# Output gates of the late tokens moved from the heads' scans to behind the expert gather

## The chip, the cores and the metric

The kernel runs on one core of a Trainium2 chip. The metric is the device time of one launch in microseconds (us); the median of 3 runs before the change is 3926.62 us (3925.56 to 3928.87).

## The reference, cut to what matters

One step of a hybrid network with one layer. 128 context tokens and 1024 latent tokens, 1152 in all, 1024 features, everything in float32:

```python
h = rmsnorm(x, norm1) * (1.0 + sc1) + sh1
q, f_fw, f_bw, v, g, xr, xg, ga, gb = split(h @ w_in)      # 4 heads x 128 columns for the first seven
o = hgrn2_forward(q, 1-f_fw, v, log f_fw) + hgrn2_backward(q, 1-f_bw, v, log f_bw)   # chunks of 32, 4 heads
y_a = (rmsnorm(o, hg_norm) * silu(g)) @ w_branch_a
hr = rglru_forward(conv4(xr)) + rglru_backward(conv4(xr))
y_b = (hr * gelu(xg)) @ w_branch_b
x = x + g1 * ((sigmoid(ga) * y_a + sigmoid(gb) * y_b) @ w_out)
h = rmsnorm(x, norm2) * (1.0 + sc2) + sh2
qh = h @ pk_w_q                        # 8 heads; scores against 2 x 128 sub-keys, top 16 of each, top 16 of the sums
out = sum over the 8 x 16 chosen experts e of gate_e * gelu(h . u[e]) * v[e]
y = rmsnorm(x + g2 * out, norm_f)
```

The two output gates that the change moves are silu(g) and gelu(xg). The tables u and v stand side by side, so the row of one expert is 8 KB; each token needs 128 of them.

## The kernel before, in words

Five engines run programs written by hand, in order, and meet at semaphores. All big buffers lie in one SBUF tensor, the arena.

The front (lines 1330 to 1711 for the queues, TensorE and ScalarE, 1716 to 1941 for VectorE) makes the normed, modulated input hT, features on the partitions, and then works head by head (4 heads). A head has 7 weight blocks W_BLOCKS: two forget blocks B_FF and B_FB, B_Q, B_XR, B_V, and the two output gates B_G and B_XG. A unit is one block for one third of the tokens (384); it is 8 products of 128x128 weights with 128x384 input, which the profile shows as 16 matmul records. Units take turns in two PSUM banks (z_of); `z_bank` waits until the unit two before has been evicted by ScalarE with its activation. In a head TensorE first projects B_FF, B_Q, B_FB, B_XR and B_V (15 units); between them, behind the second unit, `turn_head` transposes the normed output of the head before. Then comes the scan: 18 steps over the 9 token tiles, forward and backward. In each step TensorE makes scores, fills in other work (`fill`, line 1509), makes outputs and the shares of the next state; ScalarE evicts the scores, VectorE masks them and updates four states. In steps 0 to 5 the fill is the LRU's gate products (`lru_gates`); in steps 6 to 17 it is half a unit of B_G or B_XG, 6 units in all. VectorE runs the LRU's own work in steps 12 to 17 (`lru`). At the end of a head VectorE norms, and multiplies the branch outputs by the gates that lie in oA and hB.

Then come the merge for the first 384 tokens ("early", 3 tiles of 128), modulation rows, mixing, the first norms and the first queries.

The back is a loop over 9 token tiles of 64 groups. A group is 2 slots, a slot one gather of 128 rows of 8 KB by GpSimd into a ring of 8 buffers. Per group VectorE makes the two dot products (line 1317), ScalarE the gelu, VectorE two diagonal matrices (`coef`, line 1197), TensorE 16 small products (`products`, line 798); these set v_used, on which the gather four groups later waits (line 631). Behind each group `Between.run` issues what has been dealt to that group: on TensorE the remaining early queries and scores (QUERY_AT), the merge of the 768 late tokens from group 35 on at 5 products a group (MERGE_AT, `merge_late`), their mixing from 117 on, then queries of the late tiles from LATE_AT on; on ScalarE and VectorE the evictions and the top-16 searches. All of it is at fixed group numbers. Weights for it come over SP's queue in the order of `stage_b_sp` (lines 505 to 552): query pieces of 1 MB (`piece`), merge weights of 1.5 MB (`merge_in`), scores of 256 KB (`score_in`), each behind the waits that free its place.

## Time and profile before

| | us |
|---|---|
| median of 3 runs | 3926.62 |
| profiled execution | 3930.68 |
| its span, first to last instruction | 3928.9 |
| TensorE busy | 2919.7 |
| VectorE busy | 2786.8 |
| ScalarE busy | 679.4 |
| GpSimd busy | 1322.8 |

Busy time is a union of an engine's instructions; a busy TensorE need not be at its peak. The loads of the gather queue make up 1208.03 of 1343.26 MB moved. The page's slices are 98 us long.

### The profile page before, as it was taken

To read this page: it belongs to the slowest core of one execution; us is meant where nothing else is said; L and a number is where in the kernel's file an instruction comes from. 1 tells how busy PE (TensorE), PEld (TensorE's weight loads), DVE (VectorE), ACT (ScalarE), POOL (GpSimd) and SP (SyncE) were. 2 spreads that over 40 slices of the span, in tenths; PEclk is the share of its full clock that TensorE was granted. 3 is DMA by queue.
4 is the path that set the end of the run, shared out by engine and by line. 5 is a ranking of instruction groups with operands and counts; after the bars stand their busy time and mean duration, and the time that the engine had idled before them with its cause. 6 is when DMAs were issued, how large, how long until landed. Compare 5 with 4: busy or idle time off the path is not lost.

```text
span 3928.9 us, 46427 instructions
## 1 busy us (share of the span) xinstructions
PE 2919.7 (74%) x16938; PEld 1323.1 (34%) x16938; DVE 2786.8 (71%) x6838; ACT 679.4 (17%) x1397; POOL 1322.8 (34%) x1174
## 2 busy tenths in 40 slices
PE   7999999988899997856666566556656666665555
PEld 4666665555444442222322222212212222221111
DVE  5644646766787786747888768877877886877555
ACT  3543542011122220000111111110111111101000
POOL 0000000023334443434444444444444444444443
PEclk9999999999899998978888878877878877887777
DMA  4001004579999999999999999999999999999998
GB/s 191 26 28 31 25 19 178 182 274 413 415 411 405 416 403 416 412 422 416 400 407 411 407 408 416 419 408 420 408 415 414 419 411 408 418 418 401 420 421 344
DMA packets 214040, 1343.26 MB, mean 342 GB/s; under 512 B 24722, under 2 KB 45714, under 8 KB 62898
## 3 DMA queue, kind: packets, MB, share of 16 engines
q0 software_dynamic: 165888, 1208.03, 74.8%
q1 hardware_dynamic: 46628, 129.65, 8.9%
q8 instruction: 133, 2.18, 0.2%
q10 hardware_dynamic: 1296, 2.62, 0.2%
q14 instruction: 95, 0.78, 0.0%
HBM read 1326.55 MB, written 13.67 MB: 341 GB/s over the span
## 4 chain that ended last, share of the span: by engine, by line
DMA 39%; PE 34%; DVE 12%; issue 10%; POOL 2%; ACT 1%; SPq 0%; POOLq 0%; DVEq 0%; ACTq 0%
DMA arena<-in_uv,mask_b 14%; DMA arena<-in_uv,ones 12%; PE ps L798 12%; DMA arena<-in_uv,mask_f 12%; PE ps L1484 10%; DVE arena L1317 4%; PE ps L663 3%; POOL arena L632 2%; PE ps L776 2%; DVE arena L1197 2%; PE ps L1478 2%; PE ps L694 1%; DVE arena L1157 1%; PE ps L1536 1%; DMA arena<-in_w_mod 1%
## 5 line engine op out<-in xcount | busy, mean ns | idle before, releaser
L798 PE MATMUL ps<-arena 64*64 64x512 f32 x9216 | 1446.5, 754 | 944.3 <-DVE arena L1197 924.4
L1317 DVE CUSTOM_DVE_ANT_0 arena<-arena 128x1024 f32<-128x1024 f32 x1152 | 1411.3, 1225 | 736.2 <-DMA arena<-in_uv,mask_b 285.1
L798 PEld LDWEIGHTS ps<-arena 64*64 64x64 f32 x9216 | 348.6, 156 | 1883.0 <-DVE arena L1197 1380.0
L632 POOL DMA_INDIRECT arena<-in_uv,ones x384 | 441.0, 1148 | 620.2 <-PE ps L798 485.3
L632 POOL DMA_INDIRECT arena<-in_uv,mask_f x384 | 445.4, 1160 | 582.4 <-PE ps L798 497.6
L632 POOL DMA_INDIRECT arena<-in_uv,mask_b x384 | 430.8, 1122 | 586.8 <-PE ps L798 502.2
L992 ACT ACTIVATE arena<-arena 128x2 f32<-128x2 f32 x576 | 117.1, 203 | 2642.0 <-DVE arena L1317 2641.8
L1484 PE MATMUL ps<-arena 128*128 128x384 f32 x1152 | 382.8, 488 | 1.8 <-DVE arena L1778 1.8
L1197 DVE TENSOR_SCALAR arena<-arena 128x64 f32<-128x64 f32 x1152 | 307.9, 310 | 0.4 <-ACT arena L992 0.3
L776 PE MATMUL ps<-arena 128*128 128x384 f32 x768 | 269.4, 498 | 0.0
L614 POOL IOTA arena<- 128x16 f32 x1 | 0.1, 145 | 789.3 <-PE ps L676 789.3
L1484 PEld LDWEIGHTS ps<-arena 128*128 128x128 f32 x1152 | 215.3, 191 | 141.7 <-issue 3.4
L741 PEld LDWEIGHTS ps<-arena 128*128 128x128 f32 x1536 | 185.5, 198 | 88.8 <-issue 88.8
L741 PE MATMUL ps<-arena 128*128 128x128 f32 x1536 | 203.9, 288 | 1.2 <-DMA arena<-in_w_q 1.2
L776 PEld LDWEIGHTS ps<-arena 128*128 128x128 f32 x768 | 140.2, 191 | 145.9 <-issue 65.0
L1911 DVE SCALAR_TENSOR_TENSOR arena<-arena,dec,ps 128x128 f32<-128x128 f32 x272 | 94.6, 348 | 84.0 <-PE ps L1536 73.6
L694 PE MATMUL ps<-arena 128*128 128x512 f32 x288 | 134.7, 610 | 2.7 <-issue 2.7
L663 PE MATMUL ps<-arena 128*128 128x384 f32 x384 | 126.2, 488 | 1.6 <-DVE arena L1940 1.1
L1317 DVE DVE_READ_ACCUMULATOR2_ANT arena<- 128x1 f32 x1152 | 94.9, 82 | 0.0
L727 PEld LDWEIGHTS ps<-arena 128*128 128x128 f32 x768 | 87.9, 192 | 10.7 <-issue 10.7
L663 PEld LDWEIGHTS ps<-arena 128*128 128x128 f32 x384 | 72.2, 190 | 56.6 <-issue 6.8
L727 PE MATMUL ps<-arena 128*128 128x128 f32 x768 | 90.6, 277 | 0.0
(216 smaller groups left out, 2360.5 us busy)
## 6 DMA issues: line engine op xcount, KB each, us to landing
arena<-in_w_mg SPq DMA_DIRECT2D x16, 1536.0 KB, 21.1
arena<-in_w_in SPq DMA_DIRECT2D x28, 512.0 KB, 3.4
arena<-in_w_mod SPq DMA_DIRECT2D x8, 1792.0 KB
arena<-in_w_mod SPq DMA_DIRECT2D x4, 2048.0 KB, 23.1
arena<-in_w_out SPq DMA_DIRECT2D x2, 4096.0 KB, 16.9
arena<-in_w_q SPq DMA_DIRECT2D x8, 1024.0 KB, 15.4
arena<-in_w_q SPq DMA_DIRECT2D x4, 2048.0 KB, 36.5
arena<-in_uv,ones POOLq DMA_INDIRECT x384, 10.6
```

The lines of the kernel that those rows point to most:

```text
L632: nc.gpsimd.indirect_dma_start(out=RG[n % RING], out_offset=None, in_=uv, in_offset=bass.IndirectOffsetOnAxis(ap=EIDX[t % 3][:, s:s + 1], ...
L663: mm = nc.tensor.matmul(PS[:, 4 * (1 - u) + g, 0:TA], WMG[u][:, w0 + k, :], act_in[:, k, 0:TA], start=(k == 0), stop=(k == nk - 1))
L694: mm = nc.tensor.matmul(PS[:, bank, :], MG[:, k, t * P:(t + 1) * P], wo[:, k, n * 512:(n + 1) * 512], start=(k == 0), stop=(k == KD - 1))
L727: mm = nc.tensor.matmul(PS[:, 4, half * PIECE + c * P:half * PIECE + (c + 1) * P], WQP[buf][:, k, c], H2TA[t][:, k, :], start=(k == 0), st ...
L741: mm = nc.tensor.matmul(PS[:, 4, c * P:(c + 1) * P], WQ[:, k, (i * 4 + c) * P:(i * 4 + c + 1) * P], H2T[:, k, :], start=(k == 0), stop=(k ...
L776: mm = nc.tensor.matmul(PS[:, 4 + g, 0:CH], WMB(j % 2, m), act_in[:, k, sl], start=(k == 0), stop=(k == nk - 1))
L798: mm = nc.tensor.matmul(PS[c * HALF:(c + 1) * HALF, 2 * r + n, :], DG[rows, s, :], RG[s][rows, D + n * 512:D + (n + 1) * 512], start=(g == ...
L992: A(GEL[:, sl], PRE[:, sl], ACT.Gelu_apprx_tanh).then_inc(gel_r, 1)
L1197: v.tensor_scalar(DG[:, s, :], halves, GEL[:, s:s + 1], GATE[t % 3][:, g * GRP + k:g * GRP + k + 1], ALU.mult, ALU.mult).then_inc(diag_r, 1)
L1317: ins = v.tensor_tensor_reduce(u, u, h2, 1.0, 0.0, ALU.mult, ALU.add, PRE[:, s % RING:s % RING + 1])
L1484: mm = nc.tensor.matmul(z, w[:, k, :], hT[:, k, n * CH:(n + 1) * CH], start=(k == 0), stop=(k == KD - 1))
L1911: ins = v.scalar_tensor_tensor(out=to, in0=st, scalar=dec[:, d, c:c + 1], in1=share(j), op0=ALU.mult, op1=ALU.add)
```

## The change

In heads 0 to 2 the scan projects B_G and B_XG for the first third of the tokens only (`scan_units`); the first block of the next head, B_FF, takes three more units of the scan, and that head's own projections begin with B_Q. `part_of` deals these 40 products: 3 in steps 6 to 9, 2 in 10 and 11, 4 in 12 to 17. Head 3 keeps its six units in the scan, and head 0 its B_FF in front. Units are numbered by a table (`Z_NUMBER`, `z_done`) in place of a formula. At the end of heads 0 to 2 VectorE gates the first third of the tokens and stores the other two thirds ungated.

Behind the gathers the 12 left-out units (3 heads, 2 gates, 2 thirds) are made up by `put_off`: 96 products at 4 a group in groups 21 to 30 and 5 a group in 31 to 42; ScalarE evicts each unit with silu or gelu one group after its end, VectorE multiplies it into oA or hB one group later. Their weights are loaded again on SP's queue, two loads of 512 KB for each head, into places that held query pieces. The merge of the late tokens starts at group 43 instead of 35, mixing at 125 instead of 117, and the fronts of tiles 3 and 4 later by 8 and 12 groups. SP's loads in the back stand in a new order around this.

```diff
@@ -66,7 +66,7 @@
 NB = len(W_BLOCKS)
-ZC = B_END * NCH
+PUT_OFF = HEADS - 1
 TI = 2 * TILES
...
@@ -106,17 +106,48 @@
 QUERY_AT = lambda n: 1 + 3 * (n - 2)
-MERGE_AT, MERGE_STEP = 35, 5
-MIX_AT, MIX_STEP = 117, 3
+PUT_AT, PUT_STEP, PUT_STEP_LATE = (21, 31), 4, 5
+MERGE_AT, MERGE_STEP = 43, 5
+MIX_AT, MIX_STEP = 125, 3
 EARLY_TOP_AT = {(0, 0): None, (0, 1): 0, (0, 2): 18, (0, 3): 27, (1, 0): 37, (1, 1): 47, (1, 2): 65, (1, 3): 78,
                 (2, 0): 90, (2, 1): 100, (2, 2): 110, (2, 3): 129}
-LATE_AT = {3: 2 * GROUPS + 24}
+LATE_AT = {3: 2 * GROUPS + 32, 4: 3 * GROUPS + 12}
 LATE_GAP = {3: 10}
-def late_chunk(c):
-    return (B_G, B_XG)[c // NCH], c % NCH
+def scan_units(h):
+    if h < PUT_OFF:
+        return [(h, B_G, 0), (h, B_XG, 0)] + [(h + 1, B_FF, n) for n in range(NCH)]
+    return [(h, b, n) for b in (B_G, B_XG) for n in range(NCH)]
+def part_of(h, it):
+    quota = lambda n: 4 if h == PUT_OFF or n >= LRU_STEP + 1 else 3 if n < GATE_STEPS + 4 else 2
+    first = sum(quota(n) for n in range(GATE_STEPS, it))
+    return first, first + quota(it)
+assert all(part_of(h, TI - 1)[1] == len(scan_units(h)) * KD for h in range(HEADS))
+def z_numbers():
+    order = [(0, B_FF, n) for n in range(NCH)]
+    for h in range(HEADS):
+        order += [(h, b, n) for b in range(B_Q, B_G) for n in range(NCH)]
+        order += scan_units(h)
+    return {u: c for c, u in enumerate(order)}
+Z_NUMBER = z_numbers()
+Z_ALL = len(Z_NUMBER)
+def z_done(h, b):
+    return 1 + max(c for (hh, bb, n), c in Z_NUMBER.items() if (hh, bb) == (h, b))
...
@@ -247,7 +278,7 @@
     def z_of(h, b, n):
-        return PS[:, (h * ZC + b * NCH + n) % 2, 0:CH]
+        return PS[:, Z_NUMBER[h, b, n] % 2, 0:CH]
...
@@ -305,6 +336,9 @@
     PIECE_IN = (2, 3, 0, 1, 4, 2, 3, 0)
+    PUT_IN = [MG[:, :, TA + n * PIECE:TA + (n + 1) * PIECE] for n in (1, 2, 0)]
+    PUT_W = lambda d, kind, k: PUT_IN[d][:, kind * 4 + k // 2, (k % 2) * P:(k % 2 + 1) * P]
+    PUT_TMP = AR[:, A_SIG:A_SIG + CH]
     KEYS_IN = strips[:, 8:16, 0:PIECE]
...
@@ -410,6 +447,18 @@
+    def put_group(n):
+        first, then = PUT_AT
+        early = PUT_STEP * (then - first)
+        return first + n // PUT_STEP if n < early else then + (n - early) // PUT_STEP_LATE
+    def put_unit(u):
+        d, r = divmod(u, 4)
+        return d, r // 2, 1 + r % 2
+    PUT_UNITS = 4 * PUT_OFF
     def mix_group(n):
...
@@ -520,36 +569,45 @@
         piece(6)
+        def put_off(d, queries):
+            sp.wait_ge(q_r, queries)
+            for kind, b in enumerate((B_G, B_XG)):
+                sp.dma_start(PUT_IN[d][:, kind * 4:kind * 4 + 4],
+                             w_in[d, W_BLOCKS.index(b)].rearrange("p (r k) c -> p r (k c)", k=2)).then_inc(l_put[d], 16)
         sp.wait_ge(q_r, 7)
         piece(7)
+        put_off(0, 7)
+        put_off(1, 10)
         score_in(1, 0)
+        put_off(2, len(QUERY_ORDER))
         sp.wait_ge(q_r, len(QUERY_ORDER))
...
         score_in(1, 1)
+        score_in(1, 2)
         merge_in(2)
-        score_in(1, 2)
         merge_in(3)
-        merge_in(4)
         sp.wait_ge(dots, GROUPS)
         sp.dma_start(H2[0], h2_d).then_inc(l_h2, 16)
-        score_in(1, 3)
         sp.wait_ge(sum_r, 1)
         sp.dma_start(in_strips(sum_d[0]), YA).then_inc(sum_st, 16)
+        score_in(1, 3)
+        merge_in(4)
+        score_in(2, 0)
         merge_in(5)
-        score_in(2, 0)
         merge_in(6)
...
         score_in(2, 2)
+        score_in(2, 3)
         sp.wait_ge(mg_ready, KD + 2 * KD)
...
         sp.dma_start(KEYS, keys).then_inc(l_wq, 16)
-        score_in(2, 3)
         for t in range(EARLY, TILES):
...
@@ -758,6 +816,22 @@
+        def put_off(n):
+            u, k = divmod(n, KD)
+            d, kind, part = put_unit(u)
+            bank = (5, 7)[u % 2]
+            if k == 0:
+                pe.wait_ge(l_put[d], l_put0 + 32)
+                if u >= 2:
+                    pe.wait_ge(put_e, put_e0 + u - 1)
+                elif u == 1:
+                    pe.wait_ge(h2t_e, EARLY)
+            mm = nc.tensor.matmul(PS[:, bank, 0:CH], PUT_W(d, kind, k), hT[:, k, part * CH:(part + 1) * CH],
+                                  start=(k == 0), stop=(k == KD - 1))
+            if k == KD - 1:
+                mm.then_inc(put_r, 1)
         def merge_late(n):
...
@@ -770,7 +844,9 @@
                 if k == 0 and c == 0:
-                    pe.wait_ge((q_e, mg_sig, sc_e, h2t_e)[g], (12, KD, 12, EARLY)[g])
+                    pe.wait_ge((q_e, put_e, put_m, put_m)[g], (12, put_e0 + PUT_UNITS, put_m0 + PUT_UNITS, put_m0 + PUT_UNITS)[g])
+                    if g == 2:
+                        pe.wait_ge(sc_e, 12)
                 elif k == 0:
...
@@ -829,6 +905,8 @@
             b.at(QUERY_AT(n) + 3, lambda n=n, i=i: score(n, i))
+        for n in range(PUT_UNITS * KD):
+            b.at(put_group(n), lambda n=n: put_off(n))
         for n in range(2 * KD * 24):
...
@@ -911,8 +989,17 @@
+        def put_off(u):
+            kind = put_unit(u)[1]
+            act.wait_ge(put_r, u + 1)
+            if u:
+                act.wait_ge(put_m, put_m0 + u)
+            A(PUT_TMP, PS[:, (5, 7)[u % 2], 0:CH], (ACT.Silu, ACT.Gelu_apprx_tanh)[kind]).then_inc(put_e, 1)
         def merge_late(c):
             act.wait_ge(mg_gates, c + 1)
+            if c == 0:
+                act.wait_ge(put_m, put_m0 + PUT_UNITS)
             if c < 2:
...
@@ -969,6 +1056,8 @@
             b.at(at + 5, lambda n=n: scores_out(n))
+        for u in range(PUT_UNITS):
+            b.at(put_group(u * KD + KD - 1) + 1, lambda u=u: put_off(u))
         for c in range(2 * KD):
...
@@ -1040,6 +1129,12 @@
+        def put_off(u):
+            d, kind, part = put_unit(u)
+            dve.wait_ge(put_e, put_e0 + u + 1)
+            to = (oA, hB)[kind][:, d, part * CH:(part + 1) * CH]
+            v.tensor_tensor(to, to, PUT_TMP, ALU.mult).then_inc(put_m, 1)
         def merge_late(c):
...
@@ -1280,6 +1375,8 @@
                     b.at(top_at(t, i) + n, step)
+        for u in range(PUT_UNITS):
+            b.at(put_group(u * KD + KD - 1) + 2, lambda u=u: put_off(u))
         for c in range(2 * KD):
...
@@ -1479,17 +1579,17 @@
                     for k in ks:
-                        if h == 0 and b == B_FF:
+                        if hz == 0 and b == B_FF:
                             pe.wait_ge(h_ready, n * KD + k + 1)
...
-            for b in (B_FF, B_Q, B_FB, B_XR, B_V):
+            for b in (B_FF, B_Q, B_FB, B_XR, B_V)[min(h, 1):]:
                 for n in range(NCH):
-                    project(b, n)
-                    if h and b == B_FF and n == 1:
+                    project(h, b, n)
+                    if h and b == B_Q and n == 1:
                         turn_head(h - 1)
...
@@ -1511,8 +1611,8 @@
                 else:
-                    c, part = divmod(it - GATE_STEPS, 2)
-                    project(*late_chunk(c), range(part * KD // 2, (part + 1) * KD // 2))
+                    for n in range(*part_of(h, it)):
+                        project(*scan_units(h)[n // KD], (n % KD,))
...
@@ -1601,15 +1701,16 @@
         for h in range(HEADS):
-            def evac(b, n, out, func, in_=None, **kw):
-                act.wait_ge(z_ready, h * ZC + b * NCH + n + 1)
-                return A(out, z_of(h, b, n) if in_ is None else in_, func, **kw)
+            def evac(b, n, out, func, in_=None, hz=h, **kw):
+                act.wait_ge(z_ready, Z_NUMBER[hz, b, n] + 1)
+                return A(out, z_of(hz, b, n) if in_ is None else in_, func, **kw)
...
-            block_out(B_FF, SG[0], ACT.Sigmoid)
+            if h == 0:
+                block_out(B_FF, SG[0], ACT.Sigmoid)
...
@@ -1669,15 +1770,21 @@
                         ins.then_inc(z_free, 1)
-                elif (it - GATE_STEPS) % 2:
-                    b, n = late_chunk((it - GATE_STEPS) // 2)
-                    out, func = ((oA, ACT.Silu), (hB, ACT.Gelu_apprx_tanh))[b == B_XG]
-                    evac(b, n, out[:, h, n * CH:(n + 1) * CH], func).then_inc(z_free, 1)
+                    return
+                lo, hi = part_of(h, it)
+                for c in range(lo // KD, hi // KD):
+                    hz, b, n = scan_units(h)[c]
+                    sl = slice(n * CH, (n + 1) * CH)
+                    if b == B_FF:
+                        evac(b, n, SG[0][:, sl], ACT.Sigmoid, hz=hz).then_inc(z_free, 1)
+                    else:
+                        out, func = ((oA, ACT.Silu), (hB, ACT.Gelu_apprx_tanh))[b == B_XG]
+                        evac(b, n, out[:, h, sl], func).then_inc(z_free, 1)
...
                 if it == GATE_STEPS:
-                    act.wait_ge(z_free, h * ZC + B_G * NCH)
+                    act.wait_ge(z_free, z_done(h, B_G - 1))
                     for d in range(2):
...
@@ -1927,18 +2034,26 @@
-            dve.wait_ge(z_free, (h + 1) * ZC)
+            dve.wait_ge(z_free, z_done(h, B_XG))
             hc = hB[:, h, 0:N_CTX]
...
             hl = hB[:, h, N_CTX:T].rearrange("p (r c) -> p r c", c=GRID_W)
-            v.tensor_tensor(hl, hl, I[0][:, N_CTX:T].rearrange("p (c r) -> p r c", r=GRID_H),
-                            ALU.mult).then_inc(lru_done, 1)
+            il = I[0][:, N_CTX:T].rearrange("p (c r) -> p r c", r=GRID_H)
+            gated = (TA - N_CTX) // GRID_W if h < PUT_OFF else GRID_H
+            ins = v.tensor_tensor(hl[:, 0:gated], hl[:, 0:gated], il[:, 0:gated], ALU.mult)
+            if h < PUT_OFF:
+                ins = v.tensor_copy(hl[:, gated:], il[:, gated:])
+            ins.then_inc(lru_done, 1)
...
                 oc = oA[:, h, n * CH:(n + 1) * CH]
-                v.scalar_tensor_tensor(out=oc, in0=turned(n), scalar=pr[:, h, P_HN:P_HN + 1], in1=oc,
-                                       op0=ALU.mult, op1=ALU.mult).then_inc(hg_done, 1)
+                if n and h < PUT_OFF:
+                    ins = v.tensor_scalar(oc, turned(n), pr[:, h, P_HN:P_HN + 1], None, ALU.mult)
+                else:
+                    ins = v.scalar_tensor_tensor(out=oc, in0=turned(n), scalar=pr[:, h, P_HN:P_HN + 1], in1=oc,
+                                                 op0=ALU.mult, op1=ALU.mult)
+                ins.then_inc(hg_done, 1)
         stage_b_dve(dve)
...
```

The remaining lines of the diff replace the old unit formula by `z_done` in waits, name the new semaphores (put_r is new, the others are reused) and take out an unused one.

## Rows read from the trace of the kernel before

**Rows 1.** The page's busy tenths in 40 equal slices of the span.

```profile
PE   7999999988899997856666566556656666665555
...
DMA  4001004579999999999999999999999999999998
```

**Rows 2.** Stage table: stretch, its length, busy us (instructions) by engine, granted clock, DMA share, GB/s.

```profile
191.80:271.00 79.20, 79.20 (x349) 53.53 (x345) 31.64 (x38) 26.86 (x39) 0.00 (x0) 1.00 0.12 37
...
974.80:1026.60 51.80, 45.76 (x377) 30.61 (x380) 43.52 (x128) 8.39 (x20) 22.84 (x18) 0.97 1.01 417
1026.60:1098.10 71.50, 56.58 (x284) 22.70 (x276) 54.13 (x155) 10.45 (x21) 26.97 (x26) 0.88 1.02 415
1098.10:1476.00 377.90, 361.45 (x1763) 157.99 (x1763) 300.19 (x814) 80.99 (x145) 154.91 (x136) 1.00 1.01 408
3717.60:3797.10 79.50, 43.99 (x260) 10.12 (x256) 46.81 (x96) 3.25 (x16) 34.99 (x33) 0.79 1.01 421
```

**Rows 3.** Chain of waits in order of time, heads 1 and 2: start us, us, what.

```profile
203.33 51.60 PE ps L1484 x160
...
278.89 0.48 PE ps L1536 x8
...
282.05 0.48 PE ps L1536 x8
...
308.76 2.58 PE ps L1484 x8
312.83 2.58 PE ps L1484 x8
...
351.66 51.60 PE ps L1484 x160
```

**Rows 4.** VectorE's instructions in order of time, head 1: start us, us, what.

```profile
196.22 1.91 DVE L1934 TENSOR_TENSOR arena<-arena 128x1024 f32<-128x1024 f32 x1
202.72 1.67 DVE L1940 SCALAR_TENSOR_TENSOR arena<-ps,pr,arena 128x384 f32<-128x384 f32 x3 [4.58 <-PE ps L1455]
209.06 0.88 DVE L1802 TENSOR_SCALAR arena<-arena,ps_ 128x1152 f32<-128x1152 f32 x1 [4.68 <-ACT arena L1606]
...
315.50 1.35 DVE L1867 SCALAR_TENSOR_TENSOR arena<-arena 128x1152 f32<-128x1152 f32 x1
```

**Rows 5.** ScalarE's instructions in order of time, scan step 8 of head 1.

```profile
301.04 1.28 ACT L1686 ACT_TABLE_LOAD   x1
302.34 2.22 ACT L1686 ACTIVATE arena<-arena 128x1152 f32<-128x1152 f32 x2
```

**Rows 6.** Waits of TensorE from 974.8 to 1026.6: us in total, times, longest.

```profile
PE ps L798 <- DVE arena L1197: 6.0, 3, 3.0
```

**Rows 7.** TensorE's instructions in order of time, groups 21, 34, 36 and 37.

```profile
974.81 1.95 PE L798 MATMUL ps<-arena 64*64 64x512 f32 x16
...
1045.05 3.69 PE L798 MATMUL ps<-arena 64*64 64x512 f32 x16 [3.30 <-DVE arena L1197]
...
1058.80 1.95 PE L798 MATMUL ps<-arena 64*64 64x512 f32 x16
1060.67 3.49 PE L776 MATMUL ps<-arena 128*128 128x384 f32 x10
1064.10 1.95 PE L798 MATMUL ps<-arena 64*64 64x512 f32 x16
```

**Rows 8.** DMA issues from 889 to 890, then 940 to 942: KB each, us to landing.

```profile
arena<-in_w_q SPq DMA_DIRECT2D x1, 1024.0 KB, 48.3
...
arena<-in_w_q SPq DMA_DIRECT2D x1, 1024.0 KB, 27.3
arena<-in_uv,ones POOLq DMA_INDIRECT x1, 12.5
```

**Rows 9.** SP's DMA issues in order of time, from 940 to 942.

```profile
940.85 0.54 SPq L481 DMA_DIRECT2D arena<-in_w_q  x1
```

**Rows 10.** GpSimd's instructions in order of time: the first gather.

```profile
837.90 1.09 POOL L632 DMA_INDIRECT arena<-in_uv,ones  x1 [41.45 <-DVE arena L1176]
```

More of the change, by code:

```diff
@@ L214, in build @@
     tanh_w = sem("tanh_written")
-    t_ready, w1_ready = sem("modT_ready"), sem("w1_ready")
+    t_ready = sem("modT_ready")
     sq_a = sem("squares_added")
@@ L364, in build @@
     sum_d = nc.dram_tensor("sum_scratch", (EARLY, P, D), F32).ap()
+    l_put, put_e, put_m = l_x, sq_r, sq_a
+    l_put0, put_e0, put_m0 = 16, KD, KD
+    put_r = sem("put_off_ready")
     l_wm = [sem("l_wm0"), sem("l_wm1")]
@@ L658, in merge_early @@
                 if j == 1 and g == 0:
-                    pe.wait_ge(z_free, HEADS * ZC)
+                    pe.wait_ge(z_free, Z_ALL)
                 if g == 3 and j:
@@ L1370, in _ @@
             for b in range(NB):
-                sp.wait_ge(z_ready, h * ZC + (W_BLOCKS[b] + 1) * NCH)
+                sp.wait_ge(z_ready, z_done(h, W_BLOCKS[b]))
                 if not last:
@@ L1459, in z_bank, with bank_of, project @@
             def z_bank(b, n):
-                c = h * ZC + b * NCH + n
+                return bank_of(h, b, n)
+            def bank_of(hz, b, n):
+                c = Z_NUMBER[hz, b, n]
                 if c >= 2:
                     pe.wait_ge(z_free, c - 1)
-                return z_of(h, b, n)
-            def project(b, n, ks=range(KD)):
+                return z_of(hz, b, n)
+            def project(hz, b, n, ks=range(KD)):
                 if ks[0] == 0:
-                    pe.wait_ge(l_w[W_BLOCKS.index(b)], h * 16 + 16)
-                    z_bank(b, n)
-                z = z_of(h, b, n)
+                    pe.wait_ge(l_w[W_BLOCKS.index(b)], hz * 16 + 16)
+                    bank_of(hz, b, n)
+                z = z_of(hz, b, n)
                 w = W[:, W_BLOCKS.index(b)]
@@ L1555, in outputs @@
                 mm.then_inc(o_r, 1)
-            pe.wait_ge(z_free, h * ZC + (B_V + 1) * NCH)
+            pe.wait_ge(z_free, z_done(h, B_V))
             pe.wait_ge(l_s0, h * 16 + 16)
@@ L1800, in forget @@
             def forget(d):
-                dve.wait_ge(z_free, h * ZC + NCH * ((B_FF, B_FB)[d] + 1))
+                dve.wait_ge(z_free, z_done(h, (B_FF, B_FB)[d]))
                 ch(v.tensor_scalar(SG[d], SG[d], ps_[:, h, 26 + d:27 + d], ps_[:, h, 24 + d:25 + d],
@@ L1826, in keys_ @@
                 if d == 0:
-                    dve.wait_ge(z_free, h * ZC + NCH * (B_Q + 1))
+                    dve.wait_ge(z_free, z_done(h, B_Q))
                 v.tensor_tensor(QD[d], QD[d], Q, ALU.mult)
@@ L1841, in _ @@
             ch(last)
-            dve.wait_ge(z_free, h * ZC + NCH * (B_XR + 1))
+            dve.wait_ge(z_free, z_done(h, B_XR))
             for j in range(4):
```

## The prediction

> **What bounds the kernel now.** I read the page's slices first. TensorE stands at 8 or 9 tenths in slices 2 to 15 while the DMA engines are nearly idle in 2 to 6; from slice 10 on they stand at 9, and TensorE falls to 5 to 8 from 16 on [rows 1]. So there are two regimes: a front (up to some 860 us) bound by TensorE and a back bound by the gathers. Next the stage table: head 1's projections keep TensorE busy for all of their 79.2 us; groups of the gather loop without filler move 421 GB/s and take 79.5 us for 16, which is 4.97 us a group [rows 2]. (A group is two gathered slots; groups 0 to 63 are token tile 0.) Then the chain of waits over head 1, where nearly every step is a matmul [rows 3]. What TensorE does not do in front of the first gather moves the whole back forward; what is added in the back costs nothing while a group of TensorE stays under a group of gathers, and bytes always cost.
>
> The sum is made against the profiled execution: 3930.68 us, of which 3928.9 span and 1.8 around it. It lies 4.1 over the median 3926.62; I subtract differences from the median.
>
> **Front: the forget block leaves the projection phase.** Heads 1 to 3 no longer start with three B_FF units. Ten units of eight products (two records each, x160) take 51.60 us, so a product takes 0.645 and a unit 5.16 [rows 3]. Gain: 3 units, 15.5 us a head. What was beside it: VectorE's end of the previous head (until about 204.4) and its first forget step at 209.06, which waited 4.68 us for the last B_FF eviction [rows 4]. That eviction now is long done, so the step starts some 4 us earlier, ahead of need. The transposes of the old head move behind the second B_Q unit, at the same distance from the head's start. From B_FB on everything keeps its distance from TensorE. The weights' loads are asked for in the same order and a whole head ahead. I cost all of that at nothing; if VectorE were late, the 4.68 us that it waited would be lost first.
>
> **Front: the scan of heads 0 to 2.** Steps 6 to 17 carried 4 products each and were 4.07 us apart (308.76 to 312.83) [rows 3], with TensorE busy throughout. Now steps 6 to 9 carry 3, steps 10 and 11 carry 2, the rest 4. Four steps gain 0.645 each, 2.6. Steps with little filler are 3.16 apart (278.89 to 282.05), the chain of states [rows 3]; so two steps gain 0.91 each, 1.8. Sum 4.4. Against it: ScalarE at step 8 now evicts B_G between the tanh and the square roots: a table load of 1.28 more and an eviction of 0.5 in front of the square roots' 3.5 us (1.28 + 2.22) [rows 5], about 6 us in a step of 3.4. Its next eviction for the scan is due only behind the next filler, so some 0.3 us shows. I take 4.2; the bounds are 0 (ScalarE sets these steps) and 5.2 (eight products). Steps 12 to 17 stay: they keep their four products, and VectorE has its LRU operations of 1.35 us there [rows 4]. At the head's end the gating product of 1.91 us becomes a short product and a copy, and two of three operations of 0.56 us lose an operand [rows 4]: nothing either way.
>
> Front: 3 x (15.5 + 4.2) = 59 us, bounds 46 and 62.
>
> **Back: 96 products of 0.686 us come behind the gathers.** A group with five fillers is 5.30 us from product to product (1058.80 to 1064.10), the group's own products 1.87 of it; (5.30 - 1.87)/5 = 0.686 [rows 7]. Sum 66 us. They are dealt at 4 into groups 21 to 30 and at 5 into 31 to 42.
>
> Groups 21 to 30 hold the last query projections already. They took 51.8 us with TensorE busy 45.8 [rows 2]; its waits for VectorE there were 6.0 [rows 6]. With 40 x 0.686 = 27.4 more TensorE needs 73.2: here it, and not the gathers, sets the pace, 21.4 us longer.
>
> Groups 31 to 42 took 71.5 us [rows 2], because merge weights landed and some groups ran at half clock [rows 7]. TensorE now needs 12 x 5.30 and a 1.2 us score, 65 us. By bytes, 24 slots of 1.05 MB are 25.2 MB, and 415 GB/s over 71.5 us say 4.5 MB beside them: 70 us at 421 GB/s, less what moved while TensorE held the ring back. I take 68, 3.5 shorter; bounds 65 and 74.
>
> Merging, W_out's load, mixing and the late fronts follow eight groups later, in the same proportions. Until group 180 eight more groups are at 5.30 in place of 4.97: 2.6 us. In the merge stretch TensorE is busy for 361 of 378 us [rows 2], so this isn't free. The pairs of tile 3 end at group 181 where their gathers are issued from 188: covered; if they slipped by seven groups the gathers would wait. In SP's queue the score loads still come before the group that reads them; merge loads pass some score loads, and each has eight groups or more.
>
> **Back: three more megabytes on SP's queue.** Six loads of 512 KB, 3.1 MB, 7.5 us at 421 GB/s. The first third costs its 2.5 us in the groups 15 to 20; the others lie where TensorE sets the pace or stand in the 68.
>
> More matters when the first one lands. SP issues it behind the last query piece, which went out at 940.85 [rows 9], when group 14's queries were done; TensorE wants it behind group 21's products, at 976.7 (974.81 + 1.9) [rows 7]. The piece alone landed after 27.3 us; of two megabytes issued together at 889 the second took 48.3 [rows 8]. So the first gate block lands near 989, 12 us late. TensorE runs in order: behind that wait stand all products, which free the ring's slots, and so the gathers. A gather lands 12.5 us after its issue [rows 8], five slots' worth, so what is in flight drains in these 12 us; the load then gets the engines to itself. I take 11, bounds 0 and 14. TensorE then starts cold: after such gaps products took 3.69 in place of 1.95 [rows 7]; 2 us, bounds 0 and 5. The second block has six groups of over 7 us, the third about 31 us against 27.3 and a score load ahead of it: 0 to 4 more, at the edge.
>
> The Trainium skill's page DMA: Bandwidth & Descriptors (Queues, rings and completion order) says that each DMA engine goes round between the queues with work, a packet at a time. With runs of 1 KB beside gathered rows of 8 KB it would give SP a ninth of 421 GB/s, an estimate of 22 us a megabyte; the trace agrees (48.3 - 27.3 = 21). By it the load quickens as soon as the gathers run dry, which would bring the stall down toward 10, and the sum by a microsecond.
>
> VectorE's 12 added products (0.56 each [rows 4]) and ScalarE's 12 evictions (0.5 each, half of them with two table loads) lie two groups behind TensorE, which is the late one there; at nothing.
>
> **Sum.** Back: 2.5 + 11 + 2 + 21.4 - 3.5 + 2.6 = 36. Front: -59. Net -23 to -26, as the ring's slack of a group or less hides some; I take -25: 3926.6 - 25 = 3901 (median).
>
> **Rivals.**
> A. The load is in time, or its stall lies under work that waits anyway: back 23, net -36, 3890. For it: the ring holds up to four groups that TensorE can still work off, and 415 GB/s leave a transfer little to lose by order. Against: TensorE is in order, so the wait stops those groups too, and the 48.3 [rows 8]. 0.17.
> B. The scan gives nothing, since ScalarE and VectorE set it: front 46, net about -11, 3916. Against: TensorE is busy without a gap there. 0.11.
> C. Slower. TensorE is the bound of all of the back's first 120 groups, not only of groups 21 to 30: nothing of the 66 us finds a gap, and stall, cold start and load come on top: 66 + 13 = 79 against 59, 3946. It decides at the first group after 43 that runs later, against its gathers, than the same merge group before. For it: 361 of 378 us busy in the merge stretch. Against: the DMA engines are at 1.0 there too [rows 2], and 31 to 42 had 15 idle us. It turns slower once less than 20 of the 79 hide. 0.06.
> The Trainium skill's page TensorE: Matmul & The Clock Gate (Part 1: The HAM clock gate) says that the throttled clock is the default and activity releases it; by that a TensorE kept waiting could stay at 1.2 GHz and fall into C. The rows show half speed at 1045 and full speed at 1059 [rows 7].
> D. The moved blocks do not shorten the front, because another wait takes TensorE's place at the head's start: front under 40, time within 0.2% of before. 0.06.
>
> **Numbers.** Forecast 0.60 (its own range 3892 to 3909), A 0.17, B 0.11, C 0.06, D 0.06. The range takes in A and B: 3884 to 3917. A measurement of this kernel can tell 0.2%, 7.9 us, from no change: faster 0.87 (forecast, A, most of B), same 0.07, slower 0.06.
>
> **What would show it.** From head 1 on a head takes 128.6 us in place of 148.3 (203.33 to 351.66 [rows 3]); the first gather is issued near 779 in place of 838 [rows 10]. Before the first of the new products TensorE waits about 11 us for a load; groups 21 to 30 take some 84 us with TensorE at 9 tenths and the DMA engines below 9; from group 180 on the loop takes what it took. Wrong would be: a first gather later than 792, or groups 21 to 42 together longer than 165 us or shorter than 130.

## The result, and the profile after

The changed kernel takes 3907.23 us (median of 5 runs, 3901.11 to 3908.20) against 3926.62 (5 runs, 3925.56 to 3933.55): ratio 0.9941, 95% interval 0.9927 to 0.9955, so it is faster by 0.6%. Its profiled execution took 3907.51 us (span 3905.8), 23.2 less than the profiled one of before.

The page of after, busy tenths in 40 slices:

```profile
PE   7999999978999997866666666666656656665555
...
DMA  4011006498999999999999999999999999999998
```

The gathers start earlier: what stood in slice 10 of before [rows 1] stands in slice 9. Next to it stands an 8 in the DMA row that before did not have.

The chain of waits of after over head 1 and the start of head 2 (start us, us, what):

```profile
200.05 36.12 PE ps L1584 x112
236.18 16.09 PE ps L1578 x144
...
317.72 10.52 PE ps L1584 x32
328.24 0.98 PE ps L1552 x9
329.22 15.80 PE ps L1584 x49
```

A head takes 329.22 - 200.05 = 129.17 us; it took 148.33 [rows 3]. At its start stand 112 records in place of 160.

The stage table of after (stretch, its length, busy us and instructions of PE, PEld, DVE, ACT and POOL, the share of TensorE's full clock that was granted, DMA share, GB/s) for the groups 21 to 30 and 31 to 42:

```profile
922.10:1005.70 83.60, 72.55 (x457) 44.58 (x456) 48.41 (x141) 16.60 (x29) 25.26 (x20) 0.94 0.77 293
1005.70:1074.10 68.40, 62.44 (x315) 27.35 (x314) 52.92 (x148) 18.63 (x31) 26.46 (x24) 1.00 1.02 414
```

Against 51.8 and 71.5 us at a DMA share of 1.01 and 1.02 [rows 2]: in groups 21 to 30 the DMA engines, full before, stand idle for a quarter. That is the 8 of the page's slice.

TensorE's wait in that stretch (us in total, times, longest), and its instructions behind it:

```profile
PE ps L830 <- DMA arena<-in_w_in: 11.1, 1, 11.1
```

```profile
935.13 4.65 PE L830 MATMUL ps<-arena 128*128 128x384 f32 x8 [11.05 <-DMA arena<-in_w_in]
...
946.15 2.75 PE L830 MATMUL ps<-arena 128*128 128x384 f32 x8
```

The first four new products wait 11.05 us for their weights and then take 4.65 us where the next four take 2.75: 1.9 us of cold start (the granted clock is 0.60 from 935.1 to 939.7 and 1.00 from there to 946.1). The load was issued at 888.24 behind the last query piece (SP's issues in order of time):

```profile
887.65 0.54 SPq L530 DMA_DIRECT2D arena<-in_w_q  x1
888.24 67.56 SPq L575 DMA_DIRECT2D arena<-in_w_in  x4
```

935.13 - 888.24 = 46.9 us to the end of the wait, where the second of two megabytes had taken 48.3 [rows 8]. Up to 1500 us TensorE waits for no other gate load.

What moved on the DMA engines from 878 to 1000, in 40 slices of 3.05 us:

```profile
GB/s 418 417 416 406 381 345 425 405 415 421 419 405 411 415 419 417 422 417 278 30 5 56 395 236 0 304 325 374 423 422 419 316 379 317 40 344 347 381 349 158
```

The wait runs from 924 to 935, and for nearly all of it the engines are full, nearly all of it with gathers (4.26 of the 4.50 MB moved). They run dry from 935 to 945, after it: the gathers' places come free only when TensorE works again. The price of the wait is paid one ring later.

By the ends of the groups' products, in us (the time from the first gather to the end of group 0's products, 22.1 in both, is left out):

| stretch | before | after | difference |
|---|---|---|---|
| start to merge | 637.3 | 580.2 | -57.1 |
| merge to first gather | 200.6 | 202.3 | +1.7 |
| groups 0 to 20 | 116.8 | 119.4 | +2.6 |
| groups 21 to 30 | 51.8 | 83.6 | +31.8 |
| groups 31 to 42 | 71.5 | 68.4 | -3.1 |
| groups 43 to 179 | 785.8 | 787.8 | +2.0 |
| groups 180 to 574 | 2030.2 | 2029.5 | -0.7 |

### The profile page after: what moved, and what is told of

Read it like the earlier page. It is cut to its first block, busy times and chain, and to the rows that moved or that the text cites. A ratio compares the mean times of both kernels' runs of the same rounds, so it can differ in the third digit from the quotient of the medians.

```text
span 3905.8 us, 46464 instructions
## 1 busy us (share of the span) xinstructions
PE 2920.8 (75%) x16938; PEld 1318.2 (34%) x16938; DVE 2788.6 (71%) x6853; ACT 687.2 (18%) x1404; POOL 1315.2 (34%) x1174
## 4 chain that ended last, share of the span: by engine, by line
DMA 37%; PE 35%; DVE 13%; issue 10%; POOL 2%; ACT 1%; SPq 0%; POOLq 0%; DVEq 0%; ACTq 0%
DMA arena<-in_uv,mask_b 13%; PE ps L874 12%; DMA arena<-in_uv,mask_f 12%; DMA arena<-in_uv,ones 10%; PE ps L1584 7%; DVE arena L1414 4%; PE ps L852 3%; PE ps L721 3%; POOL arena L690 2%; DVE arena L1292 2%; PE ps L1578 2%; PE ps L752 1%; PE ps L785 1%; DMA arena<-in_w_in 1%; PE ps L830 1%
## 5 line engine op out<-in xcount | busy, mean ns | idle before, releaser
L690 POOL DMA_INDIRECT arena<-in_uv,mask_f x384 | 433.1, 1128 | 597.0 <-PE ps L874 505.4
L1584 PE MATMUL ps<-arena 128*128 128x384 f32 x960 | 322.5, 491 | 1.8 <-DVE arena L1885 1.8
L852 PE MATMUL ps<-arena 128*128 128x384 f32 x768 | 268.5, 497 | 0.0
L1584 PEld LDWEIGHTS ps<-arena 128*128 128x128 f32 x960 | 179.6, 192 | 117.1 <-issue 4.0
L799 PEld LDWEIGHTS ps<-arena 128*128 128x128 f32 x1536 | 186.3, 198 | 89.3 <-issue 89.3
L799 PE MATMUL ps<-arena 128*128 128x128 f32 x1536 | 204.6, 288 | 0.2 <-DMA arena<-in_w_q 0.2
L852 PEld LDWEIGHTS ps<-arena 128*128 128x128 f32 x768 | 139.7, 190 | 144.7 <-issue 63.3
L2018 DVE SCALAR_TENSOR_TENSOR arena<-arena,dec,ps 128x128 f32<-128x128 f32 x272 | 94.6, 348 | 68.0 <-PE ps L1636 59.2
L721 PE MATMUL ps<-arena 128*128 128x384 f32 x384 | 126.2, 488 | 1.6 <-DVE arena L2054 1.1
L721 PEld LDWEIGHTS ps<-arena 128*128 128x128 f32 x384 | 72.2, 190 | 56.6 <-issue 6.8
L785 PEld LDWEIGHTS ps<-arena 128*128 128x128 f32 x768 | 87.7, 192 | 10.5 <-issue 10.5
## 6 DMA issues: line engine op xcount, KB each, us to landing
arena<-in_w_q SPq DMA_DIRECT2D x8, 1024.0 KB, 15.5
```

Of the source, the lines that this page charges most:

```text
L690: nc.gpsimd.indirect_dma_start(out=RG[n % RING], out_offset=None, in_=uv, in_offset=bass.IndirectOffsetOnAxis(ap=EIDX[t % 3][:, s:s + 1], ...
L721: mm = nc.tensor.matmul(PS[:, 4 * (1 - u) + g, 0:TA], WMG[u][:, w0 + k, :], act_in[:, k, 0:TA], start=(k == 0), stop=(k == nk - 1))
L785: mm = nc.tensor.matmul(PS[:, 4, half * PIECE + c * P:half * PIECE + (c + 1) * P], WQP[buf][:, k, c], H2TA[t][:, k, :], start=(k == 0), st ...
L799: mm = nc.tensor.matmul(PS[:, 4, c * P:(c + 1) * P], WQ[:, k, (i * 4 + c) * P:(i * 4 + c + 1) * P], H2T[:, k, :], start=(k == 0), stop=(k ...
L852: mm = nc.tensor.matmul(PS[:, 4 + g, 0:CH], WMB(j % 2, m), act_in[:, k, sl], start=(k == 0), stop=(k == nk - 1))
L1584: mm = nc.tensor.matmul(z, w[:, k, :], hT[:, k, n * CH:(n + 1) * CH], start=(k == 0), stop=(k == KD - 1))
```

## Experiments

Ratios are to the kernel before, run beside each; its median lay between 3926.6 and 3932.3, so kernels are compared by their ratios and not by their medians. The last two columns are read from one profiled execution each. "0 to 179" is the time from the products of group 0 to those of group 180; it was 1025.9 before and is 1059.2 after.

| kernel | median us | ratio, 95% | groups 21 to 30 | 0 to 179 |
|---|---|---|---|---|
| front alone | 3878.38 | 0.9866 (0.9851 to 0.9881) | 50.3 | 1025.9 |
| loads alone | 3885.13 | 0.9889 (0.9873 to 0.9904) | 56.4 | 1034.4 |
| products alone | 3887.64 | 0.9882 (0.9865 to 0.9900) | 70.7 | 1043.6 |
| first load left out | 3887.90 | 0.9895 (0.9880 to 0.9910) | 70.7 | 1043.3 |
| load on ScalarE's queue | 3893.14 | 0.9901 (0.9884 to 0.9917) | 70.7 | 1046.6 |
| later and thinner | 3893.72 | 0.9908 (0.9895 to 0.9922) | 61.4 | 1047.8 |
| the same, loads ordered | 3884.85 | 0.9889 (0.9873 to 0.9906) | 60.5 | 1037.0 |
| only free groups | 3887.96 | 0.9885 (0.9867 to 0.9903) | 54.5 | 1040.2 |
| forget block back in front | 3958.11 | 1.0072 (1.0055 to 1.0089) | 77.6 | 1057.1 |
| old load order | 3905.93 | 0.9941 (0.9925 to 0.9958) | 84.1 | 1063.9 |

**Front alone.** The front and the shift of the merge by eight groups stay; loads, products, evictions and multiplications of the put-off gates go.

```diff
-        put_off(0, 7)
-        put_off(1, 10)
...
-        put_off(2, len(QUERY_ORDER))
...
-        for n in range(PUT_UNITS * KD):
-            b.at(put_group(n), lambda n=n: put_off(n))
...
```

> The new front and the eight groups' shift of merge, mixing and late fronts stay; the 96 products behind the gathers, their loads, evictions and multiplies are left out (the late tokens of heads 0 to 2 go ungated). Theory (the back pays for TensorE's overload in groups 21 to 30 and for the wait for the first load): the front's 55 us stay and the shift costs 0 to 3: 3873 us, 3869 to 3878, groups 21 to 30 near 52 us. Rival (the shift itself is what costs): 3890 or more, with groups 21 to 30 near 52 as well and the loss behind group 43.

Its stage table, groups 21 to 30 and 31 to 42:

```profile
922.00:972.40 50.40, 45.85 (x377) 30.15 (x380) 42.68 (x124) 8.24 (x19) 21.36 (x18) 0.97 1.01 414
972.40:1042.80 70.40, 37.85 (x212) 9.46 (x208) 52.70 (x152) 5.72 (x16) 29.33 (x26) 0.70 1.02 415
```

Groups 0 to 179 take what they took before, to the tenth, so the shift costs nothing that can be measured there. The first gather is issued 55.1 us earlier, and the ratio says 52.6 us of 3929 (46.8 to 58.5): as far as this can tell, the front's gain reaches the end whole. The median is 0.4 above the range expected; groups 180 to 574 took 2034.9 in this execution, 4.7 more than before, where the other kernels took 2027.4 to 2030.2; no run explains it.

**Loads alone.** As the last, with the six loads issued and not read.

> As the one before, but the six loads of 512 KB are issued; nobody waits for them or reads them. Theory: 3.1 MB more at 420 GB/s, 5 to 8 us over the run without them: 3880 us. Rival (loads in runs of 1 KB disturb the gathers far beyond their bytes and make up most of the back's 33 us): 3893 or more.

0 to 179 is 8.5 us longer than with the front alone; the medians differ by 6.8, and the intervals of the two ratios overlap. Groups 21 to 42 take 56.4 + 74.3 = 130.7 us at a DMA share of 1.02: the DMA engines are full, and the loads cost about their bytes. The rival's 3893 or more did not come.

**First load left out.** Only head 0's two loads and the wait for them go; the products stay.

```diff
-        put_off(0, 7)
...
-                pe.wait_ge(l_put[d], l_put0 + 32)
+                if d:
+                    pe.wait_ge(l_put[d], l_put0 + 32)
```

> The changed kernel, but head 0's two gate loads and the wait for them are left out (its products read what lies in that place). Theory: the 11 us of waiting, 2 us of cold clock and 2.5 us of bytes go: 3892 us (3888 to 3895), groups 21 to 30 at 71 us in place of 84. Rival (TensorE would have been late there in any case, or gives the time back in groups 31 to 42): 3901 to 3907, with groups 31 to 42 longer by what 21 to 30 gain.

Groups 21 to 30 fall from 83.6 to 70.7. That is wait and cold start, 12.9 us. Groups 31 to 42 give none of it back (68.1 against 68.4), so the rival falls; the median is 0.1 below the theory's range.

**Products alone.** All six loads and the waits for them go.

```diff
-        put_off(0, 7)
-        put_off(1, 10)
...
-        put_off(2, len(QUERY_ORDER))
...
-                pe.wait_ge(l_put[d], l_put0 + 32)
```

> The changed kernel, with the six gate loads and their waits left out (the products read what lies in the places). Theory (the overload of groups 21 to 30 is TensorE's own): they take 70 to 71 us, as without the first load alone, and the total falls by the wait, the cold clock and 7.5 us of bytes, 20 to 22 us: 3887 us (3882 to 3891). Rival (part of the overload comes from the loads beside it): groups 21 to 30 take 65 us or less.

Its stage table, groups 21 to 30:

```profile
917.30:988.00 70.70, 70.70 (x461) 43.67 (x460) 46.53 (x137) 16.51 (x28) 24.71 (x20) 1.00 0.85 319
```

70.70 busy of 70.70 at full clock: TensorE's work alone sets this length, and the DMA engines are idle beside it for part of the time (share 0.85). Over 0 to 179 the products cost 17.7. With four of the six loads beside them (the run above) it was 17.4: where TensorE sets the pace, bytes hide. So of the change's 33.3 the first load makes 15.9, of which 12.9 are in groups 21 to 30; the 3.4 in groups 0 to 20 are not told from scatter, since that stretch took 116.0 to 121.9 over all these kernels, with and without loads in it.

**Load on ScalarE's queue.** Head 0's loads go out at group 16 on ScalarE's DMA queue instead of behind the piece on SP's.

```diff
-        put_off(0, 7)
...
+        def put_in():
+            for kind, bl in enumerate((B_G, B_XG)):
+                act.dma_start(PUT_IN[0][:, kind * 4:kind * 4 + 4],
+                              w_in[0, W_BLOCKS.index(bl)].rearrange("p (r k) c -> p r (k c)", k=2)).then_inc(l_put[0], 16)
...
+            if n == 6:
+                b.at(at + 3, lambda: put_in())
```

> Complete. The changed kernel, with head 0's two gate loads issued from ScalarE's queue at group 16 in place of SP's at group 14. Theory (the load is late because it stands behind a query piece in one queue, and each queue gets its own share beside the gathers): it lands 20 to 28 us after its issue, near group 21; the wait of 11 us shrinks to 0 to 4, and 8 to 13 us go: 3897 (3893 to 3901). Rival (everything but the gathers shares one small part of the engines): it lands 35 us or more after its issue, the wait stays at 8 us or more: 3904 to 3910.

Stage table, groups 15 to 20 and 21 to 30:

```profile
885.00:923.30 38.30, 32.67 (x242) 21.81 (x240) 24.83 (x74) 3.37 (x11) 14.71 (x12) 0.87 1.02 409
923.30:994.00 70.70, 70.70 (x457) 43.64 (x456) 46.31 (x137) 16.52 (x28) 24.93 (x20) 1.00 0.89 337
```

Issued at 886.2, the load is there at group 21: the wait is gone. What the queues of SP (q1, the query piece) and of ScalarE (q10, the load) moved from 892 to 910 (packets, MB, share of the engines):

```profile
q1 hardware_dynamic: 800, 0.82, 13.2%
q10 hardware_dynamic: 801, 0.80, 12.7%
```

On SP's queue the load stood behind the piece; beside it, it moves as fast as the piece from the start. The Trainium skill says on its page DMA: Bandwidth & Descriptors (Queues, rings and completion order) that an engine goes round between the queues that have work; this run agrees, with 800 and 801 packets. Groups 15 to 20 take 38.3 against 34.6, but they took 36.9 with no gate load at all (products alone), so what the load's bytes cost there is not settled.

**Later and thinner.** 2 products a group in 23 to 30, and all that follows four groups later.

```diff
-PUT_AT, PUT_STEP, PUT_STEP_LATE = (21, 31), 4, 5
-MERGE_AT, MERGE_STEP = 43, 5
-MIX_AT, MIX_STEP = 125, 3
+PUT_AT, PUT_STEP, PUT_STEP_LATE = (23, 31), 2, 5
+MERGE_AT, MERGE_STEP = 47, 5
+MIX_AT, MIX_STEP = 129, 3
...
-LATE_AT = {3: 2 * GROUPS + 32, 4: 3 * GROUPS + 12}
+LATE_AT = {3: 2 * GROUPS + 36, 4: 3 * GROUPS + 16}
```

> Complete. The products start at group 23 and go at 2 a group up to group 30, the rest at 5 a group in 31 to 46; merge, mixing and late fronts four groups later still. Theory (overload of groups 21 to 30): TensorE needs 46 + 16 x 0.69 = 57 us in groups 21 to 30, the wait shrinks to 0 to 3 us because it is asked 12 us later, four more groups at 5.3 cost 1.3: 25 us less than the changed kernel, 3882 (3877 to 3889). Rival (the sum of TensorE's work up to the end of the merge is what counts, not where it stands): 3900 to 3910.

A miss: 3893.72 against 3877 to 3889. It is faster than the change all the same (the intervals of the ratios do not meet). Groups 21 to 30 went to 61.4, but groups 99 and 109, in the merge stretch, took 11.8 and 11.3 us. VectorE's wait there, and SP's issues in the same kernel:

```profile
DVE arena L1185 <- DMA arena<-score_scratch: 12.7, 2, 6.6
```

```profile
1335.78 0.54 SPq L566 DMA_DIRECT2D arena<-in_w_mg  x1
1336.42 0.60 SPq L561 DMA_DIRECT2D arena<-score_scratch  x1
1396.00 0.55 SPq L566 DMA_DIRECT2D arena<-in_w_mg  x1
1396.65 36.92 SPq L561 DMA_DIRECT2D arena<-score_scratch  x2
```

Score loads stand behind 1.5 MB of merge weights whose place comes free four groups later than in the change; VectorE reads the scores at an unchanged group.

**The same, loads ordered.** Two score loads go ahead of the merge loads that held them.

```diff
-        merge_in(6)
         score_in(2, 1)
-        merge_in(7)
+        merge_in(6)
         score_in(2, 2)
+        merge_in(7)
```

> Complete. As later and thinner, with the score loads (2,1) and (2,2) asked for ahead of the merge loads 6 and 7. In that kernel groups 99 and 109 took 11.8 and 11.3 us in place of 5.3, VectorE waiting 12.7 us for these two scores. Theory (they landed late because they stood behind a merge load of 1.5 MB on SP's queue): both groups go back to 5.3 to 5.6, 10 to 12 us less: 3883 us (3879 to 3888). Rival (merge loads then land late instead, or the gathers give the time back): 3890 to 3895.

Its stage table, groups 21 to 30 and 31 to 42:

```profile
919.80:980.30 60.50, 56.68 (x409) 35.31 (x408) 47.62 (x138) 12.79 (x24) 22.65 (x20) 0.97 1.02 410
980.30:1051.50 71.20, 65.04 (x321) 28.86 (x320) 53.41 (x149) 18.62 (x31) 26.88 (x26) 1.00 1.02 413
```

131.7 us at full DMA engines, where loads alone took 130.7: hardly anything but bytes is left of the cost here. VectorE no longer waits for scores. Groups 99 and 109 take 6.0 and 6.1, but the two behind each still take 7.0 to 7.7; groups 43 to 179 are 8.5 shorter than without the order, where 10 to 12 were expected. By its ratio this kernel is faster than the one before and than the change (the intervals do not meet), and it is 21 us below the kernel with the old load order, run beside it, which is as fast as the change. The ratio does not tell it from later and thinner (the intervals overlap); the trace does.

**Only free groups.** 3 products in groups 24, 27 and 30 alone, the rest from 31 on, merge from 49.

```diff
...
-        first, then = PUT_AT
-        early = PUT_STEP * (then - first)
-        return first + n // PUT_STEP if n < early else then + (n - early) // PUT_STEP_LATE
+        return (24, 27, 30)[n // 3] if n < 9 else 31 + (n - 9) // PUT_STEP_LATE
...
```

> Complete. As later, thinner and ordered, but up to group 30 only groups 24, 27 and 30, which hold no half query, get products, 3 each; the other 87 go at 5 a group from 31; merge from 49, mixing from 131, score loads ahead of merge loads. Theory (what is left of the overload sets groups 21 to 30, 60.5 us in that kernel): TensorE needs 46 + 9 x 0.69 = 52, groups 21 to 30 take 52 to 56 and two more groups are at 5.3: 4 to 8 us less than that kernel, 3879 (3875 to 3883). Rival (the gathers already set the pace of the whole there, and what is won is given back up to group 49): 3883 to 3888.

A miss, in the rival's range: groups 21 to 30 went from 60.5 to 54.5 and groups 31 to 42 from 71.2 to 73.9, still at full DMA engines. Groups 0 to 20, where the two kernels are alike, took 121.9 against 116.3. From group 0 to 42 it comes to 250.2 against 248.0, and loads alone took 249.1: the three do the same bytes in the same time. That bears out the rival, that the gathers set the pace of the whole; 0.9885 is not told from 0.9889.

**Forget block back in front.** Each head projects its own B_FF again; the scans of heads 0 to 2 carry two products in steps 6 to 13 and none after.

```diff
-        return [(h, B_G, 0), (h, B_XG, 0)] + [(h + 1, B_FF, n) for n in range(NCH)]
+        return [(h, B_G, 0), (h, B_XG, 0)]
...
-    quota = lambda n: 4 if h == PUT_OFF or n >= LRU_STEP + 1 else 3 if n < GATE_STEPS + 4 else 2
+    quota = lambda n: 4 if h == PUT_OFF else 2 if n < GATE_STEPS + 8 else 0
...
-            for b in (B_FF, B_Q, B_FB, B_XR, B_V)[min(h, 1):]:
+            for b in (B_FF, B_Q, B_FB, B_XR, B_V):
...
```

> Complete. The changed kernel, but every head projects its own forget block in front again; the scans of heads 0 to 2 carry only the two gate units, 2 products a step in steps 6 to 13 and none in 14 to 17. Theory (with so little filler the scan is set by the states' chain, 3.16 us a step, and by VectorE's LRU work in steps 12 to 17, near 4.1): the heads lose 15.5 us in front and win 1 to 4 in the scan: 3 x 12 to 3 x 14.5 more than the changed kernel, 3946 us (3940 to 3952), slower than before. Rival (TensorE's work sets the scan, step by step): 24 products less give the 15.5 us back in the scan: 3905 to 3915.

Slower than before (0.7%), by more than was expected. Its chain over the end of head 1:

```profile
200.36 51.60 PE ps L1584 x160
...
307.82 1.28 DVE arena L1973
...
314.24 2.58 DVE arena L1982 x2
...
332.71 12.47 PE ps L1584 x32
345.17 0.98 PE ps L1552 x9
346.16 23.87 PE ps L1584 x74
```

The head's period is 346.16 - 200.36 = 145.8 us, 16.6 more than in the change. Taking 24 of 40 products out of a scan saves 0.8 us of it, where I expected 1 to 4, since VectorE's LRU work is then on the chain: the block dealt into the scan is all but free there, and costs its full 15.5 us in front. The products behind this emptier scan took 12.47 us where after's took 10.52, at a granted clock of 0.85 against 1.00. These 2 us a head my estimate did not have at all.

**Old load order.** SP issues all other loads as before.

```diff
-        score_in(1, 2)
         merge_in(2)
+        score_in(1, 2)
         merge_in(3)
+        merge_in(4)
...
```

> Complete. The changed kernel with SP's merge, score and sum loads in the order of before. Theory (a score load behind a merge load that waits for its buffer comes too late for its group once the merge is eight groups later): score (1,3) is asked for behind merge load 4 at group 72 and wanted at 78, score (2,3) behind 7 MB at group 120 and wanted at 129; each late one costs 5 to 20 us: 3915 to 3935. Rival (all of these loads have room, the new order is of no account): 3904 to 3910.

My theory fell: I took the new order for needed, and expected two late score loads at 5 to 20 us each. VectorE waits once for scores:

```profile
DVE arena L1185 <- DMA arena<-score_scratch: 4.7, 1, 4.7
```

The trace has 4.7 us more in 0 to 179, but the ratio is that of the change itself. The median lies in the rival's range. Whether the order is worth these few microseconds isn't settled.

## Why the prediction was right, step by step

The forecast held: 3901 with 3884 to 3917, against 3907. The wait for the first load, the cold start behind it and TensorE's overload in groups 21 to 30 are what was forecast: leaving the load out took the first two away, and dealing the products later and thinner took most of the third. How near the sum came is partly luck (below).

**Front, 59 forecast, 55.4 measured.** The three B_FF units gave their 15.5 a head. The scan gave 3.69 instead of 4.2. The steps show why; TensorE's first share of state in steps 6 to 13 of after:

```profile
272.70 0.50 PE L1636 MATMUL ps<-arena 32*128 32x128 f32 x8
276.13 0.50 PE L1636 MATMUL ps<-arena 32*128 32x128 f32 x8
279.56 0.50 PE L1636 MATMUL ps<-arena 32*128 32x128 f32 x8
282.99 0.50 PE L1636 MATMUL ps<-arena 32*128 32x128 f32 x8
286.62 0.50 PE L1636 MATMUL ps<-arena 32*128 32x128 f32 x8
289.78 0.50 PE L1636 MATMUL ps<-arena 32*128 32x128 f32 x8
292.94 0.50 PE L1636 MATMUL ps<-arena 32*128 32x128 f32 x8
297.56 0.50 PE L1636 MATMUL ps<-arena 32*128 32x128 f32 x8
```

Three products give 3.43, two give 3.16, as worked out. The step from 282.99 is 0.2 longer than the three before it: ScalarE's gate eviction and table loads ahead of the square roots, which I had at 0.3:

```profile
280.98 1.28 ACT L1706 ACT_TABLE_LOAD   x1
282.28 0.49 ACT L1706 ACTIVATE arena<-ps 128x384 f32<-128x384 f32 x1
282.78 1.28 ACT L1793 ACT_TABLE_LOAD   x1
284.08 2.22 ACT L1793 ACTIVATE arena<-arena 128x1152 f32<-128x1152 f32 x2
```

The step from 292.94, which "stays", takes 4.62 and not 4.07: after two short steps VectorE's LRU operation stands in the chain in front of the state updates ("293.67 1.28 DVE arena L1974"). 4.44 - 0.20 - 0.55 = 3.69. That is 1.5 us over three heads. Another 1.7 went between merge and first gather, where the 32 products of line 752 took 15.67 us against 13.97, at a mean granted clock of 0.89 against 1.00, behind a gap of 2.66 us in both traces. In the nine other kernels with this front the first gather is issued at 779.1 to 783.3, so a part of the front's 3.6 is scatter.

**Bytes, 2.5 forecast.** Groups 0 to 20 grew by 2.6, but by 2.2 with no load at all (119.0 with the front alone): the term's match is chance. All six loads cost 8.5 in the trace where gathers are the bound, against 7.5 by their bytes; beside TensorE's overload the last four cost nothing that shows (17.4 against 17.7).

**Wait 11, cold clock 2, groups 21 to 30 longer by 21.4; 34.4 in sum, 31.8 measured.** Wait 11.05 and cold start 1.9 in the trace, 12.9 together by leaving the load out. One step in the working of it failed: I let the gathers in flight drain within the wait and the load have the engines to itself. They drained after it, so nothing quickened the load, and it came at 46.9 us, as the row of before said. The overload was the mis-sized term: 70.7 - 51.8 = 18.9. I added 27.4 to the 45.8 us of work that had been done at a clock of 0.97; without gaps the same work takes 70.7 - 27.4 = 43.3.

**Groups 31 to 42, -3.5 forecast, -3.1 measured. Shift, +2.6 forecast.** +2.0 in the table, but 0.3 with the front alone, which has the same shift: not told from nothing.

**Sum.** The terms add to -23, the profiles differ by 23.2. That these meet is luck: the front fell short by 3.6, and the back cost 32.2 in place of 36, 2.5 of that by the overload. I took -25 for slack in the ring, and there was none. The other 4 us to the median's -19.4 come from the profiled execution of before, which lay 4.1 over its median while that of after lay 0.3 over.

**Rivals.** A, the load in time, is refuted by its wait. B, nothing from the scan, is refuted by the 3.7 that it gave of 4.4. C, all of the back bound by TensorE, would have cost 79 in the back; it cost 33 up to group 179, of which groups 43 to 179 make 2.0, and behind the wait the granted clock was back at 1.00 by 939.7. D, another wait in place of the projections, is refuted by the head's period, which fell by 19.2.

## What to carry to other kernels

Work moved behind a DMA-bound loop is free only group by group: add the loop's own TensorE time to the new work in the very groups that take it, because ten overfull groups cost 19 us here while the twelve behind them, at five products each, were no longer than before. A load read for the first time there must be early enough by the trace's time for a load *behind its neighbour in the queue* (47 us), not alone (26 to 27); or it goes on another queue. When a schedule of fixed group numbers moves, the loads behind each wait move too: with the products four groups later the kernel gained 13 us over the change by its ratio, but two score loads came late behind merge loads, and asking for them first gave 8.5 us more in the merge's groups of the trace.

## What was not expected of the hardware

The DMA engines ran dry not during the 11 us wait but in the 10 us after it (39 GB/s on average from 935 to 945). And TensorE's clock fell in a scan with less filler. The end of a scan and the products behind it, in the kernel with the forget block back in front:

```profile
273.50:332.70 59.20, 47.21 (x416) 26.61 (x412) 42.06 (x108) 30.83 (x61) 0.00 (x0) 0.86 0.08 23
332.70:346.00 13.30, 13.30 (x43) 8.01 (x43) 5.38 (x12) 4.25 (x7) 0.00 (x0) 0.85 0.04 10
```

The same stretch cut where the clock changes:

```profile
273.50:312.70 39.20, 34.14 (x321) 19.01 (x318) 25.04 (x74) 25.64 (x43) 0.00 (x0) 1.00 0.07 18
312.70:336.60 23.90, 16.96 (x101) 9.73 (x101) 20.15 (x42) 8.47 (x23) 0.00 (x0) 0.57 0.11 34
```

The 0.57 is a mean between the two levels of 1.2 and 2.4 GHz. The clock is full through the first steps with two products; it falls around the last of them and in the steps without any, and it is still at the lower level for the first 4 us of the products behind. In the same stretch of the change, where TensorE was busy for 56.0 of 59.2 us, it is at 1.00 throughout. So filler taken out of a scan was paid for in the products that followed.
